# Writing the last prefix group's normalized rows on ScalarE instead of VectorE, in a hybrid decoder layer

### What does this kernel compute?

```python
def rmsnorm(x, w):
    xf = x.astype(jnp.float32)
    r = lax.rsqrt(jnp.mean(xf * xf, axis=-1, keepdims=True) + RMS_EPS)
    return (xf * r).astype(x.dtype) * w

h = rmsnorm(x, attn_norm_w)
proj = h @ w_in
```

### What was edited?

For group 0 the row is written by ScalarE, behind the square of the same chunk, by an activation `Copy` with the norm weight as scale. VectorE does nothing in these steps. The row has a signal of its own, `hxa`, for which the matmuls, the loads of the next chunks and the first loads of the next stage wait. The additions of the squares stay on GpSimd.

```diff
+HXS = {3: "hx", 2: "hx", 1: "hx", 0: "hxa"}
@@ pe_x
-            e.wait_ge(*S["hx"].at(g, kc))
+            e.wait_ge(*S[HXS[g]].at(g, kc))
@@ act_step, kind "x"
             e.o.activation(out=sqb[i % 2][:, 0:NG[g]], in_=xsrc(g, i)[:, 0:NG[g]], func=AF.Square).then_inc(*S["sq"].hit(g, i))
+            if g == 0:
+                if i == 0:
+                    e.wait_ge(*S["d_c0"].at("nw"))
+                    e.wait_ge(*S["full"].at("gk", 2, 3, 1))
+                e.o.activation(out=hxB[:, i, :], in_=xsrc(g, i)[:, 0:1024], func=AF.Copy, scale=nw[:, i:i + 1]).then_inc(*S["hxa"].hit(g, i))
@@ dve_step, kind "x"
             g, i = k
+            if g == 0:
+                return
...
-            if i == 0 and g == 0:
-                e.wait_ge(*S["full"].at("gk", 2, 3, 1))
             e.o.tensor_scalar_mul(out=hx[g][:, i, 0:NG[g]], in0=xsrc(g, i)[:, 0:NG[g]], scalar1=nw[:, i:i + 1]).then_inc(*S["hx"].hit(g, i))
@@ gpsimd, kind "ml", f < 2
-                    e.wait_ge(*S["hx"].at(0, i))
+                    e.wait_ge(*S["hxa"].at(0, i))
@@ sp_step, kind "xl"
-                e.wait_ge(*S["hx"].at(*prev))
+                e.wait_ge(*S[HXS[prev[0]]].at(*prev))
```

### What does the profiler show before the change?

How to read it: one execution, slowest core, us unless ns; L and a number is a source line. 1 busy time by engine, 2 the same in 40 slices (tenths; PEclk the granted TensorE clock), 3 DMA queues, 4 the chain that set the end, 5 groups by cost and what they waited for, 6 DMA issues and landing times.

```text
span 2147.9 us, 35916 instructions; the slowest of 8 cores (2123.1 to 2147.9 us)
## 1 busy us (share of the span) xinstructions
PE 2019.8 (94%) x13504; PEld 1234.9 (57%) x13572; DVE 905.5 (42%) x1340; ACT 489.5 (23%) x910; POOL 372.5 (17%) x349
## 2 busy tenths in 40 slices
PE   5989999998789989988999999999999999999997
PEld 2454444443356444556766666666666666666666
DVE  5153553257676241346664323242424242323236
ACT  3222310234333101555531210101020101010114
POOL 0000421006213011226667400000000000000000
PEclk9999999999899999989999999999999999999999
DMA  9997629736636796345329482616161616161404
GB/s 229 220 219 241 182 96 164 133 92 165 151 71 101 136 153 138 104 99 188 115 64 210 90 151 43 115 22 114 24 118 40 118 40 118 40 118 40 79 20 160
DMA packets 102983, 253.58 MB, mean 118 GB/s; under 512 B 41904, under 2 KB 49984, under 8 KB 94864
## 3 DMA queue, kind: packets, MB, share of 16 engines
q0 software_dynamic: 29040, 136.39, 36.4%
q1 hardware_dynamic: 73488, 114.84, 16.9%
q10 hardware_dynamic: 288, 0.05, 0.0%
HBM read 349.01 MB, written 38.63 MB: 180 GB/s over the span
## 4 chain that ended last, share of the span: by engine, by line
PE 76%; DMA 7%; DVE 7%; issue 3%; ACT 3%; SPq 2%; POOL 1%; DVEq 0%; ACTq 0%; another core or an unknown queue 0%; POOLq 0%
PE ps L1018 21%; PE ps L1042 21%; PE ps L633 10%; PE ps L641 9%; PE ps L982 5%; PE ps L931 3%; DMA xt_x<-xr 1%; DMA xs_x<-xo 1%; PE ps L769 1%; DMA qscr<-qst_t 1%; SPq L1988 1%; DMA vscr<-vt_p 1%; PE ps L745 1%; DMA v_own<-kout_t 1%; DVE lan_p L1504 1%
## 5 line engine op out<-in xcount | busy, mean ns | idle before, releaser
L1042 PE MATMUL ps<-HT_m,wd_m 128*128 128x348 bf16 (+3 forms) x3072 | 453.7, 310 | 0.3 <-ACT HT_m L1309 0.3
L1018 PE MATMUL ps<-A_n,wu_m 128*128 128x348 bf16 (+1 forms) x3072 | 452.9, 310 | 0.0
L1018 PEld LDWEIGHTS ps<-A_n,wu_m 128*128 128x128 bf16 x3072 | 300.3, 98 | 151.1
L1042 PEld LDWEIGHTS ps<-HT_m,wd_m 128*128 128x128 bf16 x3072 | 300.0, 98 | 151.5 <-issue 0.6
L1704 DVE TENSOR_TENSOR x1T_o<-x1T_o,ps 128x348 f32<-128x348 f32 (+3 forms) x384 | 196.0, 515 | 238.8 <-PE ps L1042 238.8
L633 PE MATMUL ps<-A_n,Wt_n 128*128 128x348 bf16 (+2 forms) x1528 | 274.3, 338 | 8.2 <-DVE qst_t L1473 6.1
L1309 ACT ACTIVATE HT_m<-rl_o 128x348 bf16<-128x348 f32 (+1 forms) x192 | 94.2, 492 | 744.1 <-DVE rl_o L1684 744.1
L1684 DVE SCALAR_TENSOR_TENSOR rl_o<-ps,rBo_n 128x348 f32<-128x348 f32 (+1 forms) x192 | 99.4, 519 | 349.6 <-PE ps L1018 343.7
L641 PE MATMUL ps<-Wt_n,A_n 128*128 128x512 bf16 (+1 forms) x986 | 225.3, 385 | 6.2 <-DMA Wt_n<-wflat 2.5
L633 PEld LDWEIGHTS ps<-A_n,Wt_n 128*128 128x128 bf16 x1536 | 151.6, 100 | 117.4 <-issue 20.6
L641 PEld LDWEIGHTS ps<-Wt_n,A_n 128*128 128x128 bf16 (+1 forms) x1008 | 96.9, 98 | 123.5 <-issue 14.8
(11 more groups left out here) (247 smaller groups left out, 1890.8 us busy)
## 6 DMA issues: line engine op xcount, KB each, us to landing
wu_m<-wu_flat POOLq DMA_DIRECT2D x16, 2048.0 KB, 13.4
wd_m<-w_down POOLq DMA_DIRECT2D x16, 2048.0 KB, 24.5
Wt_n<-wflat POOLq DMA_DIRECT2D x26, 1024.0 KB, 15.5
xc_n<-xT SPq DMA_DIRECT2D x28, 512.0 KB, 6.1
xs_x<-xT SPq DMA_DIRECT2D x17, 512.0 KB, 9.4
xt_x<-xr POOLq DMA_DIRECT2D x11, 768.0 KB, 15.8
xres_o<-xo SPq DMA_DIRECT2D x16, 520.0 KB, 5.3
wo_o<-wo_flat POOLq DMA_DIRECT2D x8, 1024.0 KB, 11.5
```

Source lines behind the costliest of these rows:

```text
L1018: ins = e.o.matmul(ps[:, 0:n], lhsT=ub[:, kc, fc * 128:(fc + 1) * 128], rhs=A[:, kc, c0:c0 + n], start=kc == 0, stop=kc == 15)
L1042: ins = e.o.matmul(ps[:, 0:n], lhsT=wd[g % 2][:, fc, dc * 128:(dc + 1) * 128], rhs=HT[g % 2][:, fc, c0:c0 + n], start=f8 == 0, stop=f8 == 7)
```

### How long did it take before?

| what | value |
|---|---|
| median of 3 runs | 2147.05 us (2143.88 to 2147.98) |
| span of the profiled execution, slowest core (0) | 2147.9 us |
| its other cores | 2123.1 to 2146.8 us |
| busy: PE, DVE, ACT, POOL | 94%, 42%, 23%, 17% |
| core 0, 500 to 530 us: PE, DVE, ACT, POOL busy | 25.00, 21.57, 15.56, 19.18 us |
| core 0, 530 to 560 us: the same | 16.70, 26.29, 9.24, 16.61 us |
| granted TensorE clock, 500 to 530 and 530 to 560 us | 0.89 and 0.83 |

### Faster or slower?

Run time stayed within half a per cent, down by 0.36%.

| | before | after |
|---|---|---|
| median of 11 runs each | 2147.87 us | 2142.04 us |
| span of the profiled execution, slowest core | 2147.9 us | 2137.3 us |
| busy: PE, DVE, ACT, POOL | 94%, 42%, 23%, 17% | 95%, 41%, 24%, 17% |
| core 0, first gate of group 1 to last square of group 0 | 493.81 to 556.66: 62.85 us | 489.47 to 545.25: 55.78 us |
| from that square to the first gate of the own tokens | 59.37 us | 59.41 us |

The ratio of after to before is 0.9964, 95% interval 0.9955 to 0.9973: 7.7 us less, worked out as 0.0036 of 2147.9 us. The medians are of all runs, and two of them before and three after fell in a slower state of the chip, while the ratio is of the others and so isn't the quotient of the medians.

What follows compares the result with a forecast made beforehand. Between about 495 and 560 us a VectorE and ScalarE chain was taken to bound the kernel. 5.9 us certain, up to 7.0 more, against 3.1 back, gave 2.8 to 9.8 us less: 2141.5 us, between 2134 and 2149.

Steps and rivals of the forecast that it cites:

- TensorE off the path there: Between about 495 and 560 us TensorE waits for the sample attention's softmax weights; the chain runs through VectorE and ScalarE.
- VectorE's rows: Eight group 0 rows on the chain, 12.9 us in four stretches: 5.9 us go for certain, up to 7.0 more may.
- Waiting handed on: GpSimd's additions stay, so part of the rows' waiting passes to the next VectorE instruction; a sample product took 2.09 us.
- ScalarE's copies: Sixteen instructions of about 1.04 us, mostly in idle time; three or so ahead of the next gate give 3.1 us back.
- The sum, and what is kept: Between 2.8 and 9.8 us less in total; behind it TensorE is the limit again, and most should be kept.
- A little more clock: A little more clock was expected with the gain; the granted clock was 0.83 in the emptiest part.
- The way to slower: Copies delay ScalarE's evictions, softmax weights and squares while VectorE's waiting stays: 2158 us, or 2152 for half; chance of slower 0.15.

### Why was the prediction right, and which of its steps were off?

The time was forecast at 2141.5 us (2134 to 2149), and the median came out at 2142.04 us. That the two are so close is in part luck: the forecast was 5.6 us below the 2147.05 us known then, and by the ratio, 0.9964, the gain is 7.7 us. The direction, the place and the mechanism were right; the sizes of two terms were off.

**The main cause.** Between 490 and 560 us the kernel goes at the pace of a chain through VectorE and ScalarE, and VectorE's rows of group 0 stood in it. A gate, by which its parts are counted here, is a group of activations on ScalarE that a scan on VectorE follows. The rows cost 9.0 us: with neither engine writing them, the stretch from the first gate of group 1 to the last square of group 0 took 53.87 us in place of 62.85. Written by ScalarE, at 1.13 to 1.14 us each, they cost 1.9 us (55.78 less 53.87), because most of the copies fall where ScalarE waits anyway. So the stretch became 7.1 us shorter, of the 7.7 us that the ratio gives.

The gain hangs on GpSimd's running additions of the squares. In two places a pair of rows stood on the chain for 4.1 us, of which 1.5 us are their own work (twice 0.74) and the rest is waiting that ended 0.6 us behind the end of an addition. When the additions were cut to 8 of 1024 columns, the same exchange made the stretch 0.8 us longer (47.80 to 48.63 us), and the two kernels ran at 0.9936 and 0.9933 of the time before. The additions cost 15.1 us with rows on VectorE, and 7.2 us with copies on ScalarE. Two things come together in this difference: rows that no longer wait for additions, and less idle time of ScalarE for the copies to hide in. How much is due to each stays open, since no run with short additions leaves out both the rows and the copies.

The Trainium skill, page "SBUF — State Buffer", section "Who interferes with whom", states that VectorE and GpSimd share a pair of ports, that an instruction which takes the pair holds it for its whole length, and that ScalarE's ports are its own. The traces agree: one row took 3.45 us and ended 0.57 us after an addition of GpSimd ended, while rows took 0.74 us alone and never over 0.79 us with short additions; ScalarE's sixteen copies of the same rows took 1.13 to 1.14 us each, with full additions and with short ones.

**TensorE off the path there.** Said: TensorE waits for the softmax weights, and the chain runs through VectorE and ScalarE. Right: in the kernel before, the chain holds no instruction of TensorE from the first gate of group 1, at 493.81 us, to 560.17 us, behind the last square. The wait for the softmax weights fell from 18.7 to 13.1 us with the change, and to 10.2 us when the additions were cut short in the kernel before.

**VectorE's rows.** Said: eight rows at 0.74 us, 5.9 us, go for certain, and up to 7.0 us of waiting more. Measured by taking the rows away from both engines, against the kernel before: 9.0 us (62.85 to 53.87 us), between 5.9 and 12.9 us. What was off is the part called certain. Four of the eight rows stood between the second and the third gate, 2.07 and 2.64 us on the chain, beside a fifth of 0.72 us that the sum left out. Taking them away brought 1.1 us there (16.48 to 15.36 us), less than the 3.0 us of own work that were counted for four, as the squares then waited for GpSimd. The other four stood in two pairs of 4.11 and 4.10 us, and taking them away brought 3.6 and 3.5 us, over half of it waiting by an estimate from the rows (7.1 less four times 0.74 us). The last 0.75 us are about those of one row behind the fourth gate, which the sum left out too.

**Waiting handed on.** Said: part of it passes to VectorE's next instruction. Right, but little of it showed on the chain: between the first two gates an instruction on eight columns, usually 0.17 us, took 0.59 us after the change, so 0.4 us were handed on. In the timeline of the kernel after, it meets an addition at another place, where ScalarE was busy until 0.6 us behind its end:

```profile
512.87 2.12 POOL L1358 TENSOR_TENSOR rBp_p<-rBp_p,sqb_n 128x1024 f32<-128x1024 f32 x1 [2.41 <-ACT sqb_n L1120]
513.11 1.91 DVE L1423 SCALAR_TENSOR_TENSOR s_c<-s_c,sbias_c 128x8 f32<-128x8 f32 x1 [0.17 <-DVE s_c L1418]
```

**ScalarE's copies.** Said: three copies on the chain, 3.1 us back. The term was mis-sized: without the copies the kernel after was 1.9 us shorter in the stretch, and copies added to VectorE's rows made it 1.8 us longer. Of the sixteen, most lie where ScalarE waits anyway: in the kernel before it idled 9.4 and 9.9 us ahead of two of the softmax weights. With and without the copies, it took 14.43 and 13.40 us between gates 1 and 2, and 16.48 and 15.36 us between gates 2 and 3; after gate 3 the copies cost nothing.

**The sum, and what is kept.** Said: 2.8 to 9.8 us, mostly kept. Measured 7.1 us, and 59.37 against 59.41 us from the last square to the own tokens' first gate, so all of it was kept up to there. A little more clock was expected as well: 0.86 was granted to core 0 in the stretch before, and 0.91 after; the sum doesn't need it. The last 0.6 us are within the interval of the ratio, 0.9955 to 0.9973, which is 5.8 to 9.7 us.

**The way to slower.** Said: 2152 us, if ScalarE's copies delayed it half of the time and VectorE's waiting stayed. It didn't come: the copies cost 1.9 of at most 16.6 us, and the additions cost 7.9 us less (15.1 less 7.2) once the rows had left VectorE. What this rival got right is that between gates 2 and 3 the exchange brought nothing, 16.48 us before and after.

### What carries over to other kernels?

An instruction of VectorE that takes several times as long in some places as in others, and ends just behind one of GpSimd, is probably waiting for it, which a run with GpSimd's instruction cut short can show (here 3.45 us, and at most 0.79 us in that run). Moved to ScalarE it may cost more by itself (1.13 us for 0.74) and still be cheaper on the path. How much is gained depends on the third engine: with GpSimd's additions short the same move brought nothing (0.9936 and 0.9933 of the time before), and shortening them alone, which leaves sums out, brought 0.64%, more than the move's 0.36%. And a new instruction that shows on the chain isn't for that a cost: copies hold 5.7 us of the chain after, and all sixteen together cost 1.9 us.

### What had not been expected of the hardware

That a VectorE instruction takes the same time at each place doesn't tell whether it waits. A scan's one-column follow-up took 1.83 us where 0.16 is its own time, four times in the stretch, before and after; the products' reductions took 1.22 us every time in the stretch, with an addition running or not. The loss goes both ways: additions that began while a scan ran took 3.16 us instead of 2.12. One such addition of the kernel before, core 0, and the follow-up that waited for it:

```profile
497.32 3.16 POOL L1352 TENSOR_TENSOR rBp_p<-rBp_p,sqb_n 128x1024 f32<-128x1024 f32 x1 [3.62 <-ACT sqb_n L1119]
498.67 1.83 DVE L1510 SCALAR_TENSOR_TENSOR nb_c<-lan_p,nb_c 128x1 f32<-128x1 f32 x1
```

The Trainium skill, page "SBUF — State Buffer", section "Who interferes with whom", says that a reduction never contends, and that an instruction with two inputs in SBUF does against a reading GpSimd. That fits both, the 1.22 us of the reductions and the 1.83 us of the small one.
